# A two-layer encoder on eight cores: split extra products and one weighing part per step in the odd layer, with four smaller reorderings elsewhere

### Which function is being tuned?

```python
def _trunk(x, p, ...):
    for i in range(2):
        h = _rmsnorm(x, g_pre[i])
        # even layer: neighbourhood attention || convolution channels
        # odd layer: latent attention || Fourier channels
        o = _even_mixer(h, ...) if i % 2 == 0 else _odd_mixer(h, ...)
        x = x + _rmsnorm(o, g_post[i])
        x = x + sigmoid(x @ w_ple_gate[i]) * (p[i] @ w_ple[i])

def _odd_mixer(h, w_in, q_norm_g, kv_norm_g, w_uq, w_ukv, w_out):
    c_q, c_kv, k_rope, g_c, f_in, g_d = _split(h @ w_in, (256, 128, 32, 512, 512, 512))
    q = (_rmsnorm(c_q, q_norm_g) @ w_uq).reshape(b, s, 8, 96)         # rope on the last 32
    kv = (_rmsnorm(c_kv, kv_norm_g) @ w_ukv).reshape(b, s, 8, 128)    # keys 64, values 64
    c_out = softmax_attention(q, kv) * silu(g_c)
    d_out = fft2(f_in in 4 groups of 128, axes=(tokens, channels)).real * silu(g_d)
    return concatenate([c_out, d_out], axis=-1) @ w_out
```

### What was edited?

1. Neighbourhood attention: the low part of V for head 0 moves from VectorE (step 2) to GpSimd, ahead of the work for heads 1 to 7.
2. Output projection of layer 0: GpSimd makes both last mixed rows before the third and fourth quarter of the second weight half, and TensorE has the first tile's side products inlined ahead of the other side turns.
3. Token gate: ScalarE does the ninth tanh ahead of h's high part and the latents.
4. Odd layer, start: the sums of squares of the query latents are scaled on GpSimd before quarters 1 to 3 of f are split, and not after quarter 1.
5. Odd layer, steps: f, gd and gc become two halves each, one per table place, ahead of or behind the scores of a step; gc is done in step 13 and no longer after the scores. One part (high or low) of one head's weighing is done per step from step 4 on. Turns and their splits are released by halves of four chunks.
6. Odd layer, end: the products with the output weights are cut by chunk and put between the last turns, weighings and folds; out1_b's first half is loaded behind out1_a, its second half is split with ScalarE's help; the embedding and gate products are interleaved with the turns of x.

```diff
@@ natten, GpSimd (VectorE's copy of it at u == 2 is removed)
-            pool.wait_ge(*projected)
+            pool.wait_ge(v0_hi, 1)
+            pool.tensor_tensor(rows_of(V[:, 0])[:, :, :, DH:P], rows_of(even.v_raw), ..., ALU.subtract).then_inc(v0_lo, 1)
             for h in range(1, HEADS):
@@ out_proj, GpSimd
             for t in range(NT):
                 mix_a(t)
-                if t in (4, 5, 6, 7):
+                for _ in range({4: 1, 5: 1, 7: 2}.get(t, 0)):
                     split_quarter(g, pool, second.pop(0))
@@ out_proj, TensorE
             turn_side(0)
-            for t in range(LEAD):
-                turn_side(t + 1)
+            turn_side(1)
+            first_side()
+            for t in range(1, LEAD + 1):
+                if t < LEAD:
+                    turn_side(t + 1)
                 side_half(t)
@@ odd_layer, GpSimd
             pool.wait_ge(g.kv_mm, NT)
             split_quarter(g, pool, fs[0])
-            pool.wait_ge(dft_mm, 1)
-            split_quarter(g, pool, fs[1])
-
-            pool.wait_ge(g.w_ready, fs[1] + 1)
+
+            pool.wait_ge(g.w_ready, fs[0] + 1)
             for i in range(2):
                 pool.wait_ge(cq_sq, i + 1)
                 rms_scale(pool, g, o.ss_q[0:HK, i:i + 1], 1, cq_pool, 2 * i)
                 pool.wait_ge(cq_pool, 2 * (i + 1))
-            for n in fs[2:]:
+            for n in fs[1:]:
                 split_quarter(g, pool, n)
@@ odd_layer, table of extras and TensorE
-EXTRAS = {1: ("kn1", "f"), 2: ("ch",), 5: ("kn2",), 9: ("kn3",), 11: ("gd",), TILES: ("gc",)}
+AHEAD_OF = {2: ("f0",), 3: ("f1",), 8: ("kn3", "gd0"), 13: ("gc1",)}
+BEHIND = {1: ("kn1",), 4: ("ch",), 7: ("kn2",), 10: ("gd1",), 12: ("gc0",)}
...
             def turn(j):
                 pe.wait_ge(exped, j + 1)
-                if j:
-                    pe.wait_ge(lo, 2 * j)
...
+                for b in range(2):
+                    if j:
+                        pe.wait_ge(lo, 2 * j - 1 + b)
...
+                    for k in range(4 * b, 4 * b + 4):
+                        tr = pe.transpose(ps[:, 4 + b, k % 4 * HK:(k % 4 + 1) * HK], o.S[0:HK, j % 2, k * P:(k + 1) * P], ...)
+                    tr.then_inc(turned, 1)
...
-            for s in range(TILES + 8):
-                if s % 2 == 0 and 0 <= (s - 6) // 2 < HEADS:
-
-                    weigh((s - 6) // 2, 1)
-                if 0 <= s - 2 < TILES:
-                    turn(s - 2)
-                for e in EXTRAS.get(s, ()):
-                    extra(e)
-                if s < TILES:
-                    scores(s)
-                if s == TILES + 1:
-                    gate_rows(1)
-                if s % 2 and 0 <= (s - 5) // 2 < HEADS:
-                    weigh((s - 5) // 2, 0)
...
+            for s in range(TILES):
+                if s >= 2:
+                    turn(s - 2)
+                for e in AHEAD_OF.get(s, ()):
+                    extra(e)
+                scores(s)
+                for e in BEHIND.get(s, ()):
+                    extra(e)
+                if s >= 4:
+                    weigh((s - 4) // 2, s % 2)
+                if s % 2 and s >= 7:
+                    fold((s - 7) // 2)
+
+            turn(TILES - 2)
+            pe.wait_ge(minned, TILES)
+            pe.wait_ge(gd_lo, 2)
+            output(0, 0, range(0, 2))
+            weigh(HEADS - 2, 0)
+            turn(TILES - 1)
+            output(0, 0, range(2, 4))
+            weigh(HEADS - 2, 1)
+            fold(HEADS - 3)
+            output(0, 1, range(4)).then_inc(out_part, 1)
+            weigh(HEADS - 1, 0)
+            weigh(HEADS - 1, 1)
+            fold(HEADS - 2)
+            output(1, 0, range(0, 2))
+            fold(HEADS - 1)
...
+            for c, i in ((0, 0), (1, 0), (0, 1)):
+                output(c, i, range(7, KC)).then_inc(out_mm, 1)
+            pe.wait_ge(p_lo, 2)
+            for u in range(2):
+                embedding(u)
+            output(1, 1, range(4, KC)).then_inc(out_mm, 1)
+            turn_x1(0)
+            pe.wait_ge(normed, HEADS)
+            embedding(2)
+            gate_of(0, 0)
+            turn_x1(1)
+            embedding(3)
+            gate_of(0, 1)
+            gate_of(1, 0)
+            gate_of(1, 1)
```

More of the change, by code:

```diff
@@ L1489, in side_half, with first_side @@
                 products(0, t, range(2), False)
-                if t == LEAD - 1:
+                if t == LEAD:
                     turn_main(0)
                 products(0, t, range(2, 4), False)
+            def first_side():
+                pe.wait_ge(*g.attn_normed)
+                pe.wait_ge(hi, split("side", 0))
+                for a, m in THREE:
+                    if a:
+                        pe.wait_ge(lo, split("side", 0))
+                    for k in range(4):
+                        if m == a and k % 2 == 0:
+                            pe.wait_ge(g.w_ready, QBASE[PIDX[f"out{l}_a"]] + k // 2 + 1)
+                        pe.matmul(product_at(0), g.XT[a][:, k, 0:P], w_at(g, f"out{l}_a", m, k * HALF, HALF), start=k + a + m == 0, stop=False)
             def turn_main(t):
@@ L1510, in _ @@
                     turn_side(t + LEAD + 1)
-                if t + LEAD < NT:
+                if t and t + LEAD < NT:
                     side_half(t + LEAD)
@@ L1664, in _ @@
                     high_quarter(g, act, second.pop(0))
+                if 0 <= u - NT - 2 < NT:
+                    high_h(u - NT - 2)
+                if 0 <= u - NT - 3 < NT:
+                    latents(u - NT - 3)
+                if NT < u < U:
+                    tanh(u)
                 if NT <= u < NT + 4:
@@ L1843, in __init__ @@
         self.dm, self.th_d = [at(sm + 4 * TOK * i, n, 4, OWN) for i, n in enumerate(("fnet", "tanh_d"))]
-        self.mixed, self.th = [at(hl + 8192 + 9984 + 4096 * i, n, 2, HALF) for i, n in enumerate(("mixed", "tanh"))]
+        self.th, self.gate = at(sm + 4 * TOK, "tanh", 2, HALF), at(sm + 8 * TOK, "gate", 2, HALF)
         self.gpost = at(hh, "gpost", D)
@@ L1937, in _ @@
             sp.dma_start(o.fold[:], g.c_fold).then_inc(late_in, 16)
-            for name in ("gd", "gc", "out1_a"):
-                for n in quarters(name):
-                    load_quarter(g, sp, n)
+            out1_b = list(quarters("out1_b"))
+            for n in [*quarters("gd"), *quarters("gc"), *quarters("out1_a"), *out1_b[:2]]:
+                load_quarter(g, sp, n)
             sp.wait_ge(scored, TILES)
@@ L1944, in _ @@
             sp.dma_start(o.w_raw[:], g.w_ple[1].rearrange("p a c -> p a c")).then_inc(tail_in, 16)
-            for n in list(quarters("out1_b"))[:2]:
+            for n in out1_b[2:]:
                 load_quarter(g, sp, n)
@@ L1949, in _ @@
             sp.dma_start(o.gpost[:], g.g_post[1:2, :].broadcast_to([P, D])).then_inc(gpost_in, 16)
-            for n in [*list(quarters("out1_b"))[2:], *quarters("gate1_a"), *quarters("gate1_b")]:
+            for n in [*quarters("gate1_a"), *quarters("gate1_b")]:
                 load_quarter(g, sp, n)
@@ L1959, in _, with split_weights @@
         def _(pool):
[L1960 to L1963, removed]
+            def split_weights(name, count=4):
+                pool.wait_ge(*slots_free[name])
+                for n in list(quarters(name))[:count]:
                     split_quarter(g, pool, n)
@@ L2015, in _ @@
                 pool.wait_ge(out_pool, 3 * (i + 1))
-            for n in quarters("gate1_b"):
-                low_quarter(g, pool, n)
+                for n in gate1_a[2:] if i == 0 else gate1_b:
+                    low_quarter(g, pool, n)
         @g.cur.scalar
@@ L2097, in extra @@
                     act.copy(o.spectrum[:, 1].rearrange("p k c -> p (k c)"), bank("ch")[:, HALF:HALF + 4 * HK]).then_inc(ch_copied, 1)
[L2098 to L2106, removed]
+                elif e[:2] == "gd":
+                    b = int(e[2])
+                    act.wait_ge(gd_mm, b + 1)
+                    act.activation(o.th_d[:, 2 * b:2 * b + 2].rearrange("p a c -> p (a c)"), bank(e)[:, 0:2 * OWN], ACT.Tanh, scale=0.5).then_inc(gd_tanh, 1)
+                elif e[:2] == "gc":
+                    i = int(e[2])
+                    act.wait_ge(gc_mm, i + 1)
+                    act.wait_ge(gd_ops, 4)
+                    act.activation(o.th[0:HK, i], bank(e)[0:HK, 0:HALF], ACT.Tanh, scale=0.5).then_inc(gc_tanh, 1)
+            for s in range(TILES + 2):
+                if s % 2 == 0 and 0 <= (s - 6) // 2 < HEADS:
+                    copy_weighed((s - 6) // 2)
                 if 0 <= s - 2 < TILES:
@@ L2125, in _ @@
             act.copy(o.w[0][:], o.w_raw[:]).then_inc(p_hi, 1)
[L2126 to L2143, removed]
+            act.wait_ge(out_part, 1)
+            high_quarter(g, act, gate1_a[0])
+            mix_high(1, 7, [ps[:, 6 + i, 0:HK] for i in range(2)])
+            high_quarter(g, act, gate1_a[1])
+            square(0, 0, 1)
+            square(1, 0, 2)
+            act.wait_ge(out_part, 3)
+            high_quarter(g, act, gate1_a[2])
```

(48 more changed lines are left out.)

233 lines of the change are left out of this document (112 added, 121 removed).

### What did one profiled run look like?

The page is one execution under the profiler, slowest core; times in us unless marked ns, Lnnn a source line. Parts: engine busy times, 40 slices in busy tenths (PEclk is TensorE's granted clock), DMA queues, the critical chain, the costliest instruction groups (busy, mean ns, idle before and its releaser), DMA issues.

```text
span 891.0 us, 12096 instructions; the slowest of 8 cores (874.6 to 891.0 us)
## 1 busy us (share of the span) xinstructions
PE 849.7 (95%) x4572; PEld 720.9 (81%) x4572; DVE 569.4 (64%) x951; ACT 342.9 (38%) x671; POOL 401.4 (45%) x277
## 2 busy tenths in 40 slices
PE   6999999999999989999998999998999979999897
PEld 5778888888888879999787888877889967788675
DVE  4579999999997867868220783334547555743432
ACT  4732023303243357877232222223333444634241
POOL 0003021403044368696657772712215765495871
PEclk9999999999999998989899999998999989999999
DMA  8831132633453536886684784545413631135341
GB/s 258 267 96 48 47 107 106 178 82 126 142 161 110 189 116 227 240 237 167 202 239 131 256 280 154 183 125 171 148 71 123 172 103 62 50 116 167 106 147 46
DMA packets 63187, 132.66 MB, mean 149 GB/s; under 512 B 10713, under 2 KB 23641, under 8 KB 63001
## 3 DMA queue, kind: packets, MB, share of 16 engines
q1 hardware_dynamic: 62553, 130.18, 47.5%
q0 software_dynamic: 576, 1.70, 0.7%
HBM read 97.98 MB, written 32.31 MB: 146 GB/s over the span
## 4 chain that ended last, share of the span: by engine, by line
PE 78%; DMA 5%; ACT 5%; DVE 4%; POOL 3%; issue 3%; SPq 2%; ACTq 0%; DVEq 0%; POOLq 0%
PE ie_ps L240 15%; PE ie_ps L243 15%; PE od_ps L2334 9%; PE gt_ps L1736 9%; PE op_ps L1474 8%; PE na_ps_pv L1047 5%; PE na_ps_t L1029 2%; DMA w_raw<-wall 2%; PE gt_ps_kv L1772 2%; PE gt_ps_p L1752 2%; DMA ie_x<-x 1%; PE op_ps L1161 1%; PE od_ps L2344 1%; PE na_ps_s L1015 1%; POOL w_lo_part L173 1%
## 5 line engine op out<-in xcount | busy, mean ns | idle before, releaser
L187 POOL TENSOR_TENSOR w_lo_part<-w_raw,w_hi_part 128x1024 fp32r<-128x1024 f32 x32 | 76.8, 2406 | 180.5 <-ACT w_hi_part L180 180.4
L640 DVE SCALAR_TENSOR_TENSOR ie_ps<-ie_u,ie_wconv,ie_ps 128x1024 f32<-128x1024 f32 x120 | 154.5, 1287 | 2.7
L171 POOL TENSOR_TENSOR w_hi_part<-w_raw,zero 128x1024 fp32r<-128x1024 f32 x36 | 70.2, 1951 | 67.5 <-PE od_ps L2334 39.3
L173 POOL TENSOR_TENSOR w_lo_part<-w_raw,w_hi_part 128x1024 fp32r<-128x1024 f32 x36 | 89.3, 2481 | 2.8
L240 PE MATMUL ie_ps<-rows_hi,w_hi_part 128*128 128x512 f32 x224 | 87.4, 390 | 0.2 <-ACT ie_tanh L542 0.2
L240 PE MATMUL ie_ps<-rows_lo,w_hi_part 128*128 128x512 f32 x224 | 87.2, 389 | 0.0
L240 PE MATMUL ie_ps<-rows_hi,w_lo_part 128*128 128x512 f32 x224 | 87.2, 389 | 0.0
L243 PE MATMUL ie_ps<-w_hi_part,rows_hi 128*128 128x512 f32 x192 | 75.5, 393 | 0.0
L243 PE MATMUL ie_ps<-w_hi_part,rows_lo 128*128 128x512 f32 x192 | 74.8, 389 | 0.0
L243 PE MATMUL ie_ps<-w_lo_part,rows_hi 128*128 128x512 f32 x192 | 74.7, 389 | 0.0
L180 ACT CAST w_hi_part<-w_raw 128x1024 fp32r<-128x1024 f32 x40 | 41.7, 1051 | 66.1 <-DMA w_raw<-wall 52.6
(11 more groups left out here) (322 smaller groups left out, 2243.4 us busy)
## 6 DMA issues: line engine op xcount, KB each, us to landing
w_raw<-wall SPq DMA_DIRECT2D x72, 512.0 KB, 4.1
w_flat<-x_fm SPq DMA_DIRECT2D x16, 256.0 KB, 11.0
ie_x<-x SPq DMA_DIRECT2D x8, 512.0 KB, 12.3
w_hi_part<-k_parts SPq DMA_DIRECT2D x8, 512.0 KB, 6.0
w_hi_part<-q_parts SPq DMA_DIRECT2D x8, 512.0 KB, 6.2
op_in<-x SPq DMA_DIRECT2D x8, 512.0 KB, 6.1
x<-op_in SPq DMA_DIRECT2D x8, 512.0 KB, 3.7
gt_x<-x SPq DMA_DIRECT2D x16, 256.0 KB, 4.8
```

Source lines behind the costliest of these rows:

```text
L171: pool.tensor_tensor(hi, raw, g.zero[:, 0:1].broadcast_to([P, QCOLS]), ALU.add).then_inc(g.w_hi, 1)
L173: pool.tensor_tensor(lo, raw, hi.bitcast(F32), ALU.subtract).then_inc(g.w_ready, 1)
L187: pool.tensor_tensor(g.W[1][:, slot, off:off + QCOLS], g.raw[:, n % 2, :], g.W[0][:, slot, off:off + QCOLS].bitcast(F32), ALU.subtract).th ...
L640: dve.scalar_tensor_tensor(ps_c, ubuf[:, cc, s:TOK + s], wconv[:, cc, s:s + 1], ps_c, ALU.mult, ALU.add).then_inc(taps, 1)
```

### How fast was the old version?

| | before |
|---|---|
| time, median of 3 runs | 893.97 us (892.34 to 895.62) |
| profiled execution: its own time | 892.83 us |
| profiled execution: span of the slowest core (core 3) | 891.0 us |
| spans of the 8 cores | 874.6 to 891.0 us |
| mean granted TensorE clock of the cores | 0.977 (core 3) to 0.993 (core 4) |
| TensorE matmul busy | 849.7 us, 95% of the span |
| VectorE, ScalarE, GpSimd busy | 569.4, 342.9, 401.4 us |
| TensorE's share of the chain that ended last | 78% |

### What did the forecast say?

The prediction took TensorE to bound the kernel. Its terms, 4.5 + 1.5 + 2 + 2 + 2, summed to 12 us, of which it kept 11, forecasting 883 us, between 875 and 890.

### What happened to the run time?

The kernel now needs 2.8% less time.

The changed kernel takes 869.9 us (median of 4 runs, 869.35 to 874.31), against 893.15 us for the kernel before (median of 4, 891.44 to 895.62). That is 23 us faster, where 883 us, 11 less, had been forecast and 875 to 890 given as the range. Some executions of every kernel here take longer, the cores of one half of the chip showing a lower granted clock, and the ratio of 0.9724, with a 95% interval of 0.9679 to 0.9769, is taken without them (of these four without 874.31 us).

A forecast was written before the change was run, and what follows sets the result against it.

The forecast's parts named there:

- What bounds it, and the direction: Whole kernel: TensorE bounds it, busy 849.7 of 891.0 us, so only idle time and clock losses can be won; faster: 0.90.
- the other outcomes: Whole kernel: a time within 0.3% of the kernel before, chance 0.06, or a slower one, chance 0.04.
- The odd layer's start: Odd layer's start: scaling the query latents before f's second quarter is split saves 4.5 us, plus 1.5 us of clock.
- The output projection: Output projection: making the mixed row before a quarter's split on GpSimd saves 2 us of TensorE's 2.3 us wait.
- The attention steps 2 us: First attention steps: halved products and a weighing part per step give TensorE work in its idle time, saving 2 us.
- the end 2 us: Odd layer's end: output products among the last heads and out1_b released sooner save 2 us.
- Natten and the gate I count as nothing: Neighbourhood attention and token gate, with the first side products: counted as no gain.
- The strongest way to the other side: Attention steps: half products holding whole PSUM pairs delay scores, nine places at 0.9 us, and output products run late: 896 us.

The follow-up runs named there:

- five parts of the change put back together: Changed kernel with old gate order, latent scaling, clumped extras and weighings, late output products, no h_rows wait: 905.27 us, against 877.83 us unaltered on the same chip.

### Why was the prediction right in its direction and fell short in size?

The main cause of the measured outcome is that TensorE, which bounds the kernel with the same 4572 matmuls before and after, no longer stands still in the token gate and the odd layer: the mean core became 19.6 us shorter. It gained 5.2 us in the gate, 5.5 at the odd layer's start and 10.4 in its attention steps and end, and lost 1.5 us in the stages ahead of the gate, where the clock took 4.7 us more in the execution measured. With five parts of the change put back together the mean core took 16.0 us more than with all of it, on one chip. Idle time of TensorE fell from 41.3 to 25.4 us per core.

**What bounds it, and the direction: right.** The change could only win stalls and what the clock takes behind them, and it did. One in ten of the chances had been given to the other outcomes.

**The odd layer's start, 4.5 us of wait and 1.5 us of clock: the sum was about right (5.5 us measured), its make-up only in part.** With GpSimd's scaling put back behind the second weight quarter, the stage took 3.8 us more. The 4.7 us wait had been read from core 3 alone, where it was the longest of the eight. On the other seven it was 2.3 to 2.8 us, in the mean of all 2.8, and the clock took 1.9 us in the whole stage. About 1.5 us more came from a line that the prediction did not weigh: GpSimd's first weight split now waits until VectorE has written the last rows of h. Without that wait VectorE's last two operations on them took 1.51 and 2.85 us, with it 0.74 and 0.75. No run takes that line out by itself; with all five parts back, it is the only one that touches this stretch.

**The output projection, 2 us for making the mixed rows ahead of the weight split: about right, not tested by itself.** TensorE waited for a mixed row on seven of the eight cores, 2.3 us on the slowest and 1.6 in the mean; after, one core still waits, 0.7 us. The stage is 1.8 us shorter in the mean (105.3 to 103.5). Its cores range from 101.3 to 108.1 us, so this is no fine measurement.

**The attention steps 2 us and the end 2 us: the largest miss; they gave 10.4.** The failed step is the size of these two terms, which I had read from two short stretches: 2 of the 4.3 us that TensorE idled in 36 us of the steps, and 2 us for an idle time of 2.35 us and a low clock in 17 us near the end. In the steps that stretch held most of the idle time (5.1 us), and I took half of it. In the end TensorE idled 9.1 us on that core and 10.4 in the mean, most of which went unread. With the extra products and weighings clumped as they had been, the steps alone took 5.8 us more. The idle time printed for them was 5.1 us before, and rose by only 4.3 when they were clumped again (1.4 to 5.7). So a stop costs more than its idle time. A matmul is recorded with 390 ns while the next one starts 227 to 230 ns later, and when the next one is held up its first 160 ns are hidden in a record that counts as busy. Counted from start to start, on one core of each run, TensorE is held up by more than 0.1 us eleven times with the clumping and five times without; these hold-ups last 7.8 and 2.3 us, of which 5.7 and 1.4 are recorded as idle. So 1.3 us of the missing 1.5 is time hidden in records. This is worked out from the records of two traces and was not run by itself. The output products put between the last heads are worth 2.5 us by the run that moved them behind the last fold. These two make 8.3 of the 10.4 us. The remaining 2 us, or 3.5 us by the run that put five parts back together, belong to parts that no run isolates: turns released by halves, gc and so out1_b ready sooner, and the embedding products between the gate's.

**"Natten and the gate I count as nothing": wrong for the gate, which gave 5.2 us.** The failed step is a term put at nothing without following its waits. TensorE waited for h_rows, the rows of h that VectorE writes, 4.2 us in two waits on the slowest core, and I did not follow these back through VectorE to ScalarE's ninth tanh. That tanh stood behind a square for which ScalarE idled 6.08 us, and the change moves it ahead. With ScalarE's order alone put back, the gate took 3.9 us more and the wait returned (4.5 us), and with all five parts back 4.6 us. The rest of the 5.2 us lies within what the clock took (2.1 us before, 0.6 after). For the neighbourhood attention (natten) no gain shows, as forecast. It is 1.8 us longer in the mean (95.6 to 97.4) and 0.2 us longer in the second profile of the changed kernel (95.8), with cores from 90 to 103 us, so no effect can be named.

**The strongest way to the other side, half products that hold a whole PSUM pair and wait for minima (0.9 us in nine places): did not come.** TensorE waits for a minimum once in the steps, 1.2 us, and for a key split 0.3 us. The places were also miscounted: extra products stand in nine steps after the change, but they stood in six before, and ten products share the pairs against seven, so only three are new. The 0.9 us was the longest wait for an exponential, not for a minimum.

**The slowest core against the mean: 3.6 us that no term held.** Before, core 3 had the lowest clock (0.977) and stood 8.3 us above the mean core, and after it was 4.7 us. A sum from one core's rows holds that core's share of clock dips. The forecast had no term for this; without it the time would be some 873.5 us, still below the range. It is not luck of one execution alone: in four of the shorter executions of the kernel before the slowest core stands 8.3 to 10.2 us above the mean, in five of the changed kernel 4.7 to 8.1. The cause stays open.

The Trainium skill's page "Perfetto Trace Analysis", section "Identifying the Most-Contended Engine", says that the busy share of matmuls is not a good measure of how close a kernel is to roofline, since pipelined instructions look smaller in the trace. The trace agrees that the share misleads, but in the other direction: its records of 390 ns are longer than their spacing of 227 ns, so part of each stop counts as busy.

### What carries over to other kernels?

Where one engine bounds a kernel and its work is fixed, list every wait of that engine over the whole span, the stages that the change touches "only a little" too, and follow each back to the order of an in-order engine two steps away. A tanh behind a square cost more than most of the larger edits gained. Count a stop at more than its printed idle time where records overlap, and read a wait on all cores and not only on the slowest one. Long uninterrupted products placed as halves between the steps of a dependent chain, together with one weighing part per step, filled its stops here, and cost 1.2 us of waiting for a PSUM pair.

### What did the runs show of the hardware?

VectorE's operations with two SBUF operands stood still beside GpSimd's weight splits. The two h_rows operations for the last tile, of 0.74 and 0.75 us, took 1.51 and 2.85 us on all eight cores, both in the kernel before and in the changed kernel with five parts put back, where GpSimd's first weight split does not wait for the rows of h. On the core looked at each ended 0.5 to 0.6 us after the GpSimd operation that had started before it (672.76 to 673.31, and 675.53 to 676.09). The Trainium skill's page "SBUF — State Buffer", section "Who interferes with whom", says that a VectorE instruction with two SBUF inputs contends with a GpSimd instruction that reads SBUF. The trace agrees. Of VectorE's 2-port modes the same section says that whoever issues first gets the shared pair for the whole instruction; the trace shows the like for these two-input operations.

The changed kernel has put such a meeting where TensorE waits for it. In the kernel before, VectorE's split of the embedding weights took 3.98 us on seven cores and 4.48 on one, but TensorE came for the result 13 us or more after it was done; now it comes 0.4 to 1.2 us after, or has to wait. On core 5, the slowest, that split lies beside GpSimd's splits of later weights at 819.59 to 824.67 us. VectorE's part first, then the stretch around it:

```profile
820.05 2.40 DVE L2343 TENSOR_TENSOR own_p_lo<-own_p_raw,own_p_hi 128x416 fp32r<-128x416 f32 x1
822.37 4.45 DVE L2343 TENSOR_TENSOR own_w_ple_lo<-own_w_ple_raw,own_w_ple_hi 128x2048 fp32r<-128x2048 f32 x1
```

```profile
817.00:835.00 18.00, 14.44 (x52) 9.99 (x51) 9.73 (x8) 6.44 (x12) 12.62 (x7) 0.81 0.48 142
```

The second operation takes 4.45 to 4.49 us on cores 2, 4 and 5 and 2.28 us on the other five. The order of starting decides it: on the three, GpSimd's split began 0.3 to 0.4 us before VectorE's operation. On cores 0, 1, 6 and 7 it began 0.1 to 0.7 us after it, and there GpSimd's took 3.9 to 4.5 us instead of 2.4. TensorE waits 3.6 us for the operation on cores 4 and 5 and 1.5 us on core 2. The mean clock is 0.81 in the stretch shown, since it is at its lower level, 1.2 GHz, in 6.8 us of it, from 825.8 us on. From the last turn to the first turn of x, cores 4 and 5 need 33.5 and 34.6 us, and the cores 0, 1, 3, 6 and 7 need 28.1 to 28.5. Which cores meet it changes from run to run: cores 1 and 7 in the second run of the same kernel. It is the largest stall left in the odd layer on these two cores. Core 2, with the same long operation, needs 29.8 us: on cores 4 and 5 VectorE came to its splits 2.1 us later, since ScalarE ahead of it waited for weight loads, of which the chain shows 7.27 and 4.50 us on core 5. How much of the wait the meeting makes can be estimated from the run with the output products moved behind the last fold, where the two operations, with no GpSimd operation under way when they began, took (core 0):

```profile
841.43 0.58 DVE L2343 TENSOR_TENSOR own_p_lo<-own_p_raw,own_p_hi 128x416 fp32r<-128x416 f32 x1
841.93 2.29 DVE L2343 TENSOR_TENSOR own_w_ple_lo<-own_w_ple_raw,own_w_ple_hi 128x2048 fp32r<-128x2048 f32 x1
```

Begun at 820.05 us on core 5, they would be done at 822.8 by these durations and not at 826.8, and TensorE, which came for them at 823.3, would not have waited. By this estimate the late loads alone would have cost nothing, and the meeting made the wait. No run takes the one without the other.
